# Interleaving four tokens in the PSUM layout of the expert gates

### What does this kernel compute?

```python
def peer(h, wq, keys, u_tab, v_tab):
    ...
    s_top, i_top = lax.top_k(s, PEER_TOPK)
    ...
    best, pos = lax.top_k(cand, PEER_TOPK)
    idx = jnp.take_along_axis(cand_idx, pos, axis=-1)
    gates = jax.nn.softmax(best, axis=-1)
    ...
        u = u_tab[ii]
        act = jax.nn.gelu(jnp.einsum('bthkd,btd->bthk', u, hh).astype(F32)) * gg
        vv = v_tab[ii]
        return jnp.einsum('bthk,bthkd->btd', act.astype(h.dtype), vv)
```

### What does the change do?

In PSUM the 128 x 128 matrix of a token took 128 elements in a row, four tokens after one another in a bank. Now the four tokens of a bank are interleaved: column i of token t goes to element 4 i + t, so a matmul writes every fourth f32 of a bank. ScalarE's copy, which ran token by token and wrote `held` with 32 elements between one value and the next, now runs bank by bank through PSUM in order, and writes four tokens of one expert next to each other before it goes on 32 elements to the next expert. The numbers, sizes and order of instructions are the same.

```diff
                     for tk in range(BT):
                         g, t = divmod(tk, Q)
-                        bank = psum[:, 2 + tk // BANK, :].rearrange("p (t i) -> p t i", t=BANK)
+                        bank = psum[:, 2 + tk // BANK, :].rearrange("p (i t) -> p i t", t=BANK)
                         for x in range(2):
-                            mm = nc.tensor.matmul(bank[:, tk % BANK, :], hot_j[b][:, g, :, t], part[b][:, x, g, :, t],
+                            mm = nc.tensor.matmul(bank[:, :, tk % BANK], hot_j[b][:, g, :, t], part[b][:, x, g, :, t],
                                                   start=(x == 0), stop=(x == 1), skip_group_check=True)
...
-                    a.activation(held[c % 2][:, :, k * BT:(k + 1) * BT].rearrange("p i t -> p t i"),
-                                 psum[:, 2:2 + BT // BANK, :].rearrange("p g (t i) -> p (g t) i", t=BANK), ACT.Copy, scale=1.0 / GSCALE).then_inc(s["gate_copied"], 1)
+                    a.activation(held[c % 2][:, :, k * BT:(k + 1) * BT].rearrange("p i (g t) -> p g i t", t=BANK),
+                                 psum[:, 2:2 + BT // BANK, :].rearrange("p g (i t) -> p g i t", t=BANK), ACT.Copy, scale=1.0 / GSCALE).then_inc(s["gate_copied"], 1)
```

### Where does the old version spend its time?

The page is one execution under the profiler, slowest core; times in us unless marked ns, Lnnn a source line. Parts: engine busy times, 40 slices in busy tenths (PEclk is TensorE's granted clock), DMA queues, the critical chain, the costliest instruction groups (busy, mean ns, idle before and its releaser), DMA issues. The chain is left out here.

```text
span 5292.8 us, 57162 instructions
## 1 busy us (share of the span) xinstructions
PE 4831.8 (91%) x23336; PEld 3979.7 (75%) x23336; DVE 2594.4 (49%) x4137; ACT 1794.1 (34%) x2112; POOL 206.9 (4%) x76
## 2 busy tenths in 40 slices
PE   4699688879999999999989977987999999999998
PEld 4587666658888888888868766665788888888887
DVE  7322544238965543674442244433697554344444
ACT  3322322223345542222322233223333555222222
POOL 0000210000200000000000021000021000000000
PEclk9899888989999999999989988888999999999999
DMA  3323023212445566666652211321144555566664
GB/s 148 153 96 127 20 82 135 80 56 81 143 153 202 202 210 199 194 188 194 191 193 96 105 59 66 120 99 52 65 145 142 201 205 203 193 195 195 196 192 159
DMA packets 321380, 758.99 MB, mean 143 GB/s; under 512 B 19040, under 2 KB 167264, under 8 KB 300896
## 3 DMA queue, kind: packets, MB, share of 16 engines
q1 hardware_dynamic: 321120, 755.33, 42.4%
HBM read 582.77 MB, written 168.30 MB: 142 GB/s over the span
## 5 line engine op out<-in xcount | busy, mean ns | idle before, releaser
L1743 PE MATMUL psum<-vl,ah 128*128 128x512 f32 x2048 | 798.8, 390 | 12.8 <-DVE al L1928 12.8
L1743 PE MATMUL psum<-vh,al 128*128 128x512 f32 x2048 | 798.3, 390 | 0.0
L1743 PE MATMUL psum<-vh,ah 128*128 128x512 f32 x2048 | 798.1, 390 | 0.0
L1926 DVE TENSOR_TENSOR vl<-v,vh 128x1024 fp32r<-128x1024 f32 x256 | 313.6, 1225 | 717.4 <-ACT vh L1800 717.4
L1841 DVE TENSOR_TENSOR ul<-u,uh 128x1024 fp32r<-128x1024 f32 x256 | 364.7, 1426 | 593.8 <-ACT uh L1769 591.3
L294 DVE TENSOR_TENSOR w_lo<-w,w_hi 128x1024 fp32r<-128x1024 f32 x200 | 243.8, 1225 | 765.1 <-ACT w_hi L289 764.6
L1800 ACT CAST vh<-v 128x1024 fp32r<-128x1024 f32 x256 | 269.3, 1052 | 966.1 <-PE psum L1743 927.4
L1709 PE MATMUL psum<-h_lo,uh 128*128 128x512 f32 x2048 | 517.9, 395 | 14.2 <-DVE ul L1841 14.2
L1709 PE MATMUL psum<-h_hi,ul 128*128 128x512 f32 x2048 | 506.6, 390 | 0.0
L1709 PE MATMUL psum<-h_hi,uh 128*128 128x512 f32 x2048 | 505.8, 389 | 0.0
L1743 PEld LDWEIGHTS psum<-vl,ah 128*128 128x128 f32 x2048 | 385.2, 188 | 94.8 <-DVE vl L1926 15.1
(11 more groups left out here) (410 smaller groups left out, 6367.5 us busy)
## 6 DMA issues: line engine op xcount, KB each, us to landing
u<-in_peer_u SPq DMA_DIRECT2D x256, 512.0 KB, 3.8
v<-in_peer_v SPq DMA_DIRECT2D x256, 512.0 KB, 3.6
gelu_of_dots<-ge SPq DMA_DIRECT2D x256, 256.0 KB, 2.2
gates_by_token<-held SPq DMA_DIRECT2D x32, 2048.0 KB, 7.5
act<-gelu_of_dots SPq DMA_DIRECT2D x64, 1024.0 KB, 6.4
gate<-gates_by_token SPq DMA_DIRECT2D x64, 1024.0 KB, 10.1
w<-in_w_fm SPq DMA_DIRECT2D x14, 2048.0 KB, 8.1
w<-in_w_gate SPq DMA_DIRECT2D x12, 2048.0 KB, 8.0
```

Of the source, the lines that this page charges most:

```text
L1743: mm = nc.tensor.matmul(psum[:, 2 * b + half, :], w[p][:, b * P:(b + 1) * P], q[p][:, half * W:(half + 1) * W], start=(n == 0 and x == 0), ...
L1926: v.tensor_tensor(vl[p][:], vv[p][:], vh[p][:].bitcast(F32), ALU.subtract).then_inc(s["v_lo"], 1)
```

### How fast was the old version?

| | us |
|---|---|
| median of 3 runs (lowest to highest) | 5288.79 (5286.27 to 5294.57) |
| the profiled execution's own time | 5294.57 |
| span of its trace | 5292.8 |
| TensorE matmuls busy | 4831.8 (91%) |
| VectorE busy | 2594.4 (49%) |
| ScalarE busy | 1794.1 (34%) |

### What was predicted before the run?

The prediction took TensorE to bound the gate-building stretches. Some 109 us for its scattered writes, with almost none of the copy's 136 us saving on the path, gave 5398 us against about 5287 us without that slowdown; range 5284 to 5425 us.

### Faster or slower?

Run time went up by 1.8%.

The changed kernel took 5382.81 us (median of 4 runs, 5381.19 to 5390.24), the kernel before 5287.53 us (median of 4 runs, 5279.21 to 5294.57). The ratio is 1.0182, with a 95% interval of 1.0168 to 1.0198: slower by 95.3 us. That is clear of the noise, and under the 2% from which a change counts here as slower.

A forecast was written before the change was run, and what follows sets the result against it.

The forecast's parts named there:

- The limit: Stretches where gates are built: TensorE sets the pace, busy 538 of 540 and 544 of 544 us; ScalarE busy only half.
- the copy's saving: ScalarE's copy out of PSUM: up to 2.1 us a step, 136 us in all, at most a few us off the end.
- The copy's new duration: ScalarE's copy of 2048 elements: about 1.9 us in place of 4.05 us, at 0.87 ns an element.
- the order of reading and the runs written: ScalarE's copy after the change: reads PSUM in order and writes runs of four, so it may save time.
- The term for TensorE: TensorE's products writing scattered PSUM columns: some 109 us added on the path, taken a little under 116 us.
- a doubling: Each one-hot product on TensorE takes twice its time: 64 x 1.82 = 116 us added, with nothing to hide them.
- that second case: TensorE writes scattered columns at its usual pace; only the copy's off-path saving remains: about 5287 us, chance of same 0.36.
- The reason given for the doubling: TensorE's scattered PSUM writes priced by the nearest row, ScalarE's copy, where scattered writes cost 2.1 times ordered ones.
- the distance of 16 bytes and the adding: Each product writes 128 columns to PSUM 16 bytes apart and adds its second half likewise; no row prices that.

### Why the prediction came out as it did

The main cause: TensorE writes the interleaved layout at about half its pace. The gates of 16 tokens are one step, in which 32 matmuls (the products) write four banks of PSUM. A step held the engine for 3.42 us in place of 1.82 us, and 64 steps of 1.60 us more are 102.4 us, in stretches where TensorE hardly idles. With the interleaved matmuls and a copy as slow as before, the kernel took 5391.03 us; with the matmuls in a row and the fast copy alone, 5280.42 us against 5280.61 us before. With the new copy unaltered, and the matmuls writing pairs of columns side by side, it took 5280.39 us (the gates then land in wrong places, but the work is the same).

- The limit was read rightly. The prediction held that TensorE sets the pace and that the copy's saving stays off the path. TensorE was busy 538 of 540 us and 544 of 544 us in the two stretches of these products, so what a product loses there, the end loses, and what ScalarE gains there is lost in waiting. The copy's saving of 2.17 us a step brought nothing: with the fast copy alone, ScalarE's wait for the dot products, ahead of the Gelu, rose by 137 us (717.8 to 854.5), nearly all of the 139 us saved.
- The copy's new duration was put at about 1.9 us, from a cast of 1024 elements in 1.04 us and a Gelu of 512 in 0.60 us; it took 1.88 us. The prediction named both the order of reading and the runs written. Only the second counts: reading PSUM in strides and writing runs of four took 1.88 us too, and writing single values took 4.05 us with PSUM read in order and 4.01 us with the interleaved PSUM.
- The term for TensorE was right in sign and a little too large. The prediction took a doubling, 116 us, shaded to 109 us; the step grew by a factor of 1.88 (3.42 / 1.82), 102.4 us. The difference of the medians, 95.3 us, is smaller still, because executions of one layout lie up to 13 us apart (5276.73 to 5289.65 us in 19 runs of the kernel before). In the two traces the kernel before took 13.6 us longer outside its steps, where nothing was changed, while in each layer the way from the first step to the last grew by 49.6 us, 31 times 1.60 us.
- The chances missed narrowly, and the range said little. A slowdown of 2% or more had 0.61 and a time within 2% had 0.36; the measured 1.8% is in the second. The reason for that second case, that TensorE writes scattered columns at its usual pace, was wrong all the same. The range of 5284 to 5425 us held both cases.
- The reason given for the doubling was a guess that came out near by luck. It was borrowed from ScalarE's copy, where single values written to SBUF cost 2.1 times what ordered ones do: another engine, and another memory. The runs show a likeness: single values cost about twice as much (4.05 against 1.88 us for the copy, 107 against 57 ns for a product), and pairs little or nothing more (2.09 us, 57 ns). No run ties the one to the other. The prediction also named the distance of 16 bytes and the adding; neither counts, as 8 bytes cost the same and so did plain writes.
- What TensorE pays for, by the runs: every column that stands alone. Alone at 8 bytes or at 16 bytes, a step takes 3.43 or 3.42 us, 107 ns a product; in pairs, with 32 bytes from pair to pair, 1.82 us, 57 ns. Adding is not the cause, for without it a step took 3.42 us. At the granted clock of 1.00 (2.4 GHz), 107 ns are about 257 cycles for 128 columns, two a column; the whole row takes 57 ns, about 137 cycles. That the engine needs two cycles for each aligned 8-byte piece fits all four layouts (in a row, in pairs, alone at 8 and at 16 bytes), as an estimate from these times, but isn't shown: pairs that straddle such pieces weren't tried, so the alignment stays open.
- The clock is not behind it, though half a clock would give about as much (114 ns, twice 57): the granted clock stayed at 1.00, and the dot products between the steps kept eight matmuls in 1.81 us, as before.

The Trainium skill, in "PSUM — Partial Sum Buffer", table of specifications, says that any non-contiguous pattern slows matmuls significantly. The slow layouts agree (107 against 57 ns), the pairs don't: they are non-contiguous and ran at 57 ns, and the measurement decides. The Trainium skill's "Advanced Engine Details and Errata", section on memory cachelines, puts it as every two consecutive elements that should be contiguous; by that the pairs run at full pace, and the trace agrees. The same section says of SBUF that at least two accesses to a 16-byte line are needed for its latency not to show; the copy's 4.05, 2.09 and 1.88 us for runs of one, two and four values of 4 bytes agree.

### What carries over to other kernels?

Before a layout is turned around to make a copy cheaper, see which engine the stretch waits for: here an idle engine was given 139 us and the full one was charged 102 us. If a copy out of PSUM is slow because it scatters what it writes, change the order in which the copy walks, not where the matmul writes: the copy fell from 4.05 to 1.88 us with the matmuls left in a row, since ScalarE read PSUM in strides at no cost. Here even that left the time as it was, because ScalarE wasn't the limit. If a matmul has to interleave, keep its columns in pairs: pairs, each on an 8-byte boundary, ran at 57 ns, single columns at 107 ns. The copy beside them was not fitted to the pairs, so its duration there is open.

### What did the hardware show beyond that?

ScalarE's read of 2048 values from PSUM took 1881 ns both in order and 512 bytes apart, while TensorE, on its side of the same memory, lost nearly half its pace in its writes at a distance of 8 bytes. For the copy's writes to SBUF two neighbours were nearly enough: 2088 ns in the mean with runs of two against 1881 ns with runs of four and 4051 ns with single values. And the weight loads of the products, which overlap the matmuls, showed longer durations behind the slow writes: 135 ns in place of 97 ns in the median, with the same weights read in the same way.
